# Merging equal neighbouring strips in a block that several experts share

## The chip, the core and the metric

The kernel runs on one core of one Trainium2 chip. The metric is the device time of one execution in microseconds (us), the median of three runs. Times of the trace are those of one profiled execution.

## The reference

The reference computes two transformer blocks on 1024 tokens and 256 context tokens of width 1024, all in float32. The change touches the last part only, the mixture of experts. Cut to that part:

```python
def _moe_ffn(h, router_w, router_b, w1, w3, w2, sw1, sw3, sw2):
    scores = jax.nn.sigmoid((h @ router_w).astype(f32))      # 1024 tokens, 64 experts
    ...                                                      # groups limit the choice
    _, idx = lax.top_k(sel, TOP_K)                           # 8 experts for each token
    wts = jnp.take_along_axis(scores, idx, axis=1)
    wts = wts / jnp.sum(wts, -1, keepdims=True) * ROUTED_SCALE
    ...
    def body(acc, blk):                                      # a block of rows of one expert
        tok, wt, e = blk
        xb = h[tok]
        hid = jax.nn.silu(xb @ w1[e]) * (xb @ w3[e])         # 1024 -> 2 x 256
        return acc.at[tok].add(wt[:, None] * (hid @ w2[e]).astype(f32)), None
    ...
    return routed.astype(h.dtype) + shared
```

## The kernel before, in words

The kernel goes through stages with a gate between them, at which every engine waits. The expert stage is the last but one; the class `blocks` (L3015) writes its instructions for all engines.

*Blocks and strips.* A block is 128 rows, a row being one token for one expert. Experts are sorted by their number of tokens, and each gets a fixed capacity from the list `CAPS`, counted in strips of 32 rows (15, 12, 11, then 9 down to 2), in the order of `TURN`, which alternates a large one and a small one. That makes 316 strips, which fill 79 blocks (`q`) without gaps, so a block can hold strips of up to three experts. `whose` (L3024) names the owner `i` of each strip. What a block computes is laid out before the run; which expert stands behind owner `i` is read at run time.

*Parts.* `self.parts[q]` (L3031) lists the pieces in which TensorE works on block `q`: an owner and a slice of 32, 64 or 128 rows. One size `n` is chosen for the whole block: the largest of 1, 2 and 4 strips at which no piece has two owners. `self.rows[q]` (L3033) gives each owner's whole range of rows in the block; scatters and the waits for them go by it.

*One block on TensorE.* `turn_x` (L3082) transposes the gathered rows with 8 matmuls against the identity (L3088). `up` (L3091) multiplies them by the owner's weights: 8 steps `k` over the width of 1024, and in each step one matmul for each part with 512 moving columns (L3100). A part of 32 rows is a matmul with a stationary tile of 128 x 32, which takes 32 of the array's 128 columns and writes 32 of the 128 partitions of a PSUM bank; the parts of a block write different partitions. `turn_h` (L3103) transposes the hidden rows (L3108), and `down` (L3111) has 4 steps (2 halves of the output, 2 halves of the hidden width), again with one matmul for each part (L3120). Each float32 matmul of the program appears in the trace as two weight loads and two matmul records, two passes over the same columns.

*Order.* For each `q`, TensorE's queue has up(q), turn_h(q-1), turn_x(q+1), down(q-1). ScalarE and VectorE evict what it writes (L3172, L3143, L3178, L3185, L3150) and compute the gated activation (L3192, L3157).

*Transfers.* SyncE loads an expert's weights, 3 MB, into one of 6 slots (L3046), each after the `down` of the block that last used the slot. GpSimd issues, for each `q`, the gather of block q+3 (L3056) and then the scatter of block q-1 (L3067), which adds rows into memory. A scatter has one piece for each owner in the block, and the first piece of an owner waits until all pieces of the owner before it have landed.

A second phase for experts that overflow their capacity (`rest`) follows; its blocks have one owner each, and with these inputs it isn't run. Then a last stage adds and normalises (L3273).

Of the kernel before, what the change touches and what calls it, by code (L numbers as in the profile page):

```python
# [269 lines left out]
def program(nc, A, B, out, ar, ps, sems, known, pe, dve, act, pool, sp):  # L270
# [2352 lines left out]
    def moe_sparse(m2):  # L2623
# [391 lines left out]
        class blocks:  # L3015
# [3 lines left out]
            def __init__(self, S, q0, turns, word, counts, ld, st):  # L3019

                self.S, self.q0, self.q1, self.ld, self.st = S, q0, q0 + sum(turns) // 4, ld, st
                self.n, self.j = len(turns), word
                self.points = lambda: [c.of(S) for c in counts]
                whose = [i for i, n in enumerate(turns) for _ in range(n)]  # L3024
                self.last = {i: q0 + n // 4 for n, i in enumerate(whose)}
                self.parts = {}
                for q in range(q0, self.q1):
                    own = whose[4 * (q - q0):4 * (q - q0) + 4]
                    n = max(m for m in (1, 2, 4) if all(len(set(own[c:c + m])) == 1 for c in range(0, 4, m)))
                    parts = [(own[c], slice(32 * c, 32 * (c + n))) for c in range(0, 4, n)]  # L3030
                    self.parts[q] = parts  # L3031
                assert max(turns) <= 13 or turns[0] == max(turns) <= 16
                self.rows = {q: [(i, slice(min(r.start for j, r in self.parts[q] if j == i), max(r.stop for j, r in self.parts[q] if j == i)))  # L3033
                                 for i in sorted({j for j, r in self.parts[q]})] for q in self.parts}
                self.of = {i: [(q, n) for q in self.rows for n, piece in enumerate(self.rows[q]) if piece[0] == i] for i in range(self.n)}
# [471 lines left out]
```

## Time and profile before

| | |
|---|---|
| median of 3 runs | 5055.07 us (5054.98 to 5059.33) |
| the profiled execution's own time | 5059.33 us |
| its span, first to last instruction | 5057.5 us |
| mean granted TensorE clock | 0.911 of full |
| TensorE matmuls busy | 4293.7 us, 85% of the span |
| TensorE weight loads busy | 2406.0 us, 48% |
| VectorE, ScalarE, GpSimd busy | 1984.6, 1360.4, 520.9 us |
| expert stage on TensorE | 3975 to 4961 us |

PE is TensorE's matmul side and PEld its weight loads, which overlap matmuls. Busy time is the time in which at least one instruction of a kind runs: several matmuls beside each other are counted once. "Idle before" is the idle time of the engine just before an instruction, with what ended it; "issue" means that the profile shows nothing that was waited for.

### The profile page before, as it was taken

How to read it: one execution, taken by the hardware profiler on the slowest of the kernel's cores; microseconds unless marked ns; L12 is line 12 of the kernel's file. 1: busy time of each engine (PE TensorE's matmuls, PEld its weight loads, DVE VectorE, ACT ScalarE, POOL GpSimd, SP SyncE). 2: the span in 40 equal slices, each digit the busy share in tenths (PEclk: the TensorE clock that was granted, in tenths of full speed). 3: DMA queues.
4: the chain of work that ended last, by engine and by line, in shares of the span. 5: the costliest groups of instructions: out<-in, count | busy, mean ns of one | idle time of the engine just before them, and what ended most of it. 6: DMA issues, size and time to landing. Idle time of an engine off the chain costs nothing. (4 is left out here: it accounts for less than half of the span.)

```text
span 5057.5 us, 68248 instructions
## 1 busy us (share of the span) xinstructions
PE 4293.7 (85%) x27634; PEld 2406.0 (48%) x27634; DVE 1984.6 (39%) x4148; ACT 1360.4 (27%) x3110; POOL 520.9 (10%) x564
## 2 busy tenths in 40 slices
PE   6998799999997999999987626787688899999992
PEld 2454466644444665444456515676235343333331
DVE  1631556613515663321026576665345111111115
ACT  2111545511115553111024333332032111111110
POOL 0000000000000000000000001221003322222220
PEclk8999889999998999999988857988798899999996
DMA  4011000120210004311110030000303688889884
GB/s 184 21 62 67 5 14 14 71 84 27 64 65 5 14 14 163 117 51 67 67 61 2 2 97 2 3 3 2 108 0 125 263 259 275 276 296 337 303 262 131
DMA packets 147952, 503.23 MB, mean 100 GB/s; under 512 B 22721, under 2 KB 71474, under 8 KB 134194
## 3 DMA queue, kind: packets, MB, share of 16 engines
q1 hardware_dynamic: 110338, 377.80, 20.0%
q0 software_dynamic: 37296, 120.99, 9.1%
q8 instruction: 224, 3.67, 0.3%
q14 instruction: 94, 0.77, 0.0%
HBM read 402.42 MB, written 96.32 MB: 99 GB/s over the span
## 5 line engine op out<-in xcount | busy, mean ns | idle before, releaser
L697 PE MATMUL banks<-arena 128*128 128x512 f32 (+1 forms) x2928 | 1108.2, 540 | 16.5 <-DMA arena<-in_w_in 10.8
L697 PEld LDWEIGHTS banks<-arena 128*128 128x128 f32 x2928 | 559.0, 191 | 564.0 <-issue 522.8
L3100 PE MATMUL banks<-arena 128*32 128x512 f32 (+2 forms) x2896 | 560.5, 594 | 3.1 <-DMA arena<-in_experts 2.3
L884 PE MATMUL banks<-arena 128*128 128x512 f32 (+1 forms) x896 | 373.5, 571 | 23.4 <-DMA arena<-y_d 17.7
L1248 PE MATMUL banks<-arena 96*128 96x512 f32 (+1 forms) x800 | 376.9, 554 | 11.7 <-ACT arena L1351 10.0
L3100 PEld LDWEIGHTS banks<-arena 128*32 128x32 f32 (+2 forms) x2896 | 197.8, 130 | 356.9 <-issue 354.2
L1298 DVE TENSOR_REDUCE arena<-banks 128x1 f32<-128x512 f32 (+1 forms) x400 | 238.1, 595 | 242.6 <-PE banks L1248 241.1
L3120 PE MATMUL banks<-arena 128*32 128x512 f32 (+2 forms) x1448 | 296.3, 615 | 1.3 <-ACT arena L3178 1.3
L884 PEld LDWEIGHTS banks<-arena 128*128 128x128 f32 x896 | 171.6, 193 | 218.6 <-issue 213.3
L3067 POOL DMA_INDIRECT r_d<-arena x125 | 181.4, 1451 | 702.5 <-DMA r_d<-arena 278.3
L3157 DVE SCALAR_TENSOR_TENSOR arena<-arena,banks 128x256 f32<-128x256 f32 x79 | 38.1, 482 | 533.9 <-ACT arena L3192 533.9
L1256 PEld LDWEIGHTS banks<-arena 128*128 128x128 f32 x1312 | 171.7, 143 | 154.0 <-issue 123.3
L1351 ACT ACTIVATE arena<-banks,arena 128x512 f32<-128x512 f32 (+1 forms) x400 | 239.3, 606 | 15.9 <-DVE arena L1307 2.8
L1256 PE MATMUL banks<-arena 128*128 128x128 f32 x1312 | 214.0, 277 | 0.1
L1357 ACT ACTIVATE arena<-banks 128x256 f32<-128x256 f32 (+1 forms) x272 | 131.8, 484 | 289.5 <-PE banks L1256 289.3
L1269 PE MATMUL banks<-arena 128*64 128x128 f32 x2624 | 191.9, 283 | 17.5 <-DVE arena L1312 13.4
L896 DVE SCALAR_TENSOR_TENSOR arena<-banks,arena 128x512 f32<-128x512 f32 (+1 forms) x56 | 39.9, 712 | 385.1 <-PE banks L884 385.1
L715 ACT ACTIVATE arena<-banks 128x512 f32<-128x512 f32 (+1 forms) x94 | 51.4, 547 | 514.2 <-PE banks L697 514.2
L723 ACT ACTIVATE arena<-banks 128x512 f32<-128x512 f32 (+3 forms) x95 | 50.5, 532 | 465.9 <-PE banks L697 460.5
L804 DVE SCALAR_TENSOR_TENSOR arena<-arena 128x1296 f32<-128x1296 f32 (+1 forms) x120 | 171.2, 1427 | 4.3
L1269 PEld LDWEIGHTS banks<-arena 128*64 128x64 f32 x2624 | 142.5, 138 | 57.4 <-DVE arena L1312 26.5
L3192 ACT ACTIVATE arena<-banks 128x256 f32<-128x256 f32 x79 | 30.5, 386 | 508.3 <-PE banks L3100 508.3
(507 smaller groups left out, 5658.4 us busy)
## 6 DMA issues: line engine op xcount, KB each, us to landing
arena<-in_experts SPq DMA_DIRECT2D x64, 3072.0 KB, 12.9
arena<-in_ada_w SPq DMA_DIRECT2D x12, 2048.0 KB, 7.6
arena<-in_w_in SPq DMA_DIRECT2D x19, 1024.0 KB, 5.7
arena<-in_w_mod SPq DMA_DIRECT2D x8, 2048.0 KB, 17.9
arena<-in_w_in SPq DMA_DIRECT2D x7, 2048.0 KB, 8.9
arena<-in_w_out SPq DMA_DIRECT2D x6, 2048.0 KB, 10.6
arena<-in_w_mod SPq DMA_DIRECT2D x8, 1024.0 KB, 5.2
u<-arena POOLq DMA_DIRECT2D x28, 256.0 KB, 2.3
```

The lines of the kernel that those rows point to most:

```text
L697: i = e.matmul(self.out_of(n), lhs, rhs, start=k == 0, stop=k == KT - 1)
L804: e.scalar_tensor_tensor(z[:, lo:hi], a[:, lo - 15 + j:hi - 15 + j], reg(cw + 2 * j + ft, 1), z[:, lo:hi], ALU.mult, ALU.add).then_inc(Vn. ...
L884: i = e.matmul(bank(n % 4)[:, 0:nn], w[:, q, :], H[:, q, t0:t0 + nn], start=q == 0, stop=q == KT - 1)
L1248: op = e.matmul(bank(q)[:, 0:P * jn], QT[:, h, P * ti:P * ti + P], KTt[:, h, P * j0:P * (j0 + jn)], start=True, stop=True)
L1256: op = e.transpose(bank(3 + q)[:, P * j:P * j + P], pr[n % 2][:, P * (j0 + j):P * (j0 + j) + P], ident)
L1269: op = e.matmul(b[64 * (h % 2):64 * (h % 2) + 64, 0:P], V[:, j, 64 * h:64 * h + 64], ptr[n % 4][:, P * j:P * j + P], start=j == 0, stop=j ...
L1298: e.tensor_reduce(c[:, q:q + 1], bank(q)[:, 0:P * jn], AX.X, ALU.max).then_inc(Vn.hit(), 1)
L1351: e.activation(pr[n % 2][:, P * j0:P * (j0 + jn)], bank(q)[:, 0:P * jn], ACT.Exp, bias=c[:, 3:4], scale=SM, accum_out=c[:, 4 + q:5 + q]).t ...
L1357: e.activation(ptr[n % 4][:, P * j0:P * (j0 + jn)], bank(3 + q)[:, 0:P * jn], ACT.Copy).then_inc(Sn.hit("turn", n, q), 1)
L3067: e.indirect_dma_start(r_d, bass.IndirectOffsetOnAxis(ap=lists[rows.start][0:rows.stop - rows.start, q, 0:1].bitcast(U32), axis=0), og[(q ...
L3100: op = e.matmul(ABK[(q - q0) % 2][rows, :], xT[(q - q0) % 2][:, P * k:P * k + P][:, rows], weights[:, i % SLOTS, 512 * k:512 * k + 512], s ...
L3120: op = e.matmul(OBK[rows, 512 * n:512 * n + 512], hT[(q - q0) % 2][:, P * f:P * f + P][:, rows], weights[:, i % SLOTS, o:o + 512], start=f ...
```

## The change

The size of a piece is now chosen for each position in the block instead of once for the block. Going from strip 0 to 3, the code takes the largest of 1, 2 and 4 strips that begins at a multiple of its own size and has one owner, and goes on behind it. A block with owners a, a, a, b is cut into 64, 32 and 32 rows and one with a, b, b, b into 32, 32 and 64, where both were four pieces of 32 rows before.

```diff
                 for q in range(q0, self.q1):
-                    own = whose[4 * (q - q0):4 * (q - q0) + 4]
-                    n = max(m for m in (1, 2, 4) if all(len(set(own[c:c + m])) == 1 for c in range(0, 4, m)))
-                    parts = [(own[c], slice(32 * c, 32 * (c + n))) for c in range(0, 4, n)]
+                    own, c, parts = whose[4 * (q - q0):4 * (q - q0) + 4], 0, []
+                    while c < 4:
+                        n = max(m for m in (1, 2, 4) if c % m == 0 and own[c:c + m] == [own[c]] * m)
+                        parts.append((own[c], slice(32 * c, 32 * (c + n))))
+                        c += n
                     self.parts[q] = parts
```

## Rows read from the trace of the kernel before

**Rows 1.** Busy time in the expert stage (stretch in us; PEclk is the granted clock).

```profile
core 0: us, PE busy (x) PEld busy (x) DVE busy (x) ACT busy (x) POOL busy (x), PEclk, DMA share, GB/s
3975.00:4961.00 986.00, 938.35 (x5125) 384.73 (x5126) 146.14 (x235) 148.55 (x314) 254.46 (x199) 0.97 0.86 284
```

**Rows 2.** Waits of TensorE, 3975 to 4961 us: total, times, longest.

```profile
PE banks L3088 <- DMA arena<-h_d,arena: 44.6, 8, 7.5
```

**Rows 3.** Groups of matmuls by shape, 3975 to 4961 us (xcount | busy us, mean ns).

```profile
L3100 PE MATMUL banks<-arena 128*128 128x512 f32 x592 | 263.4, 598 | 3.1 <-DMA arena<-in_experts 2.3 <-DVE arena L3143 0.8
L3100 PE MATMUL banks<-arena 128*32 128x512 f32 x1920 | 212.0, 593 | 0.0
...
L3100 PE MATMUL banks<-arena 128*64 128x512 f32 x384 | 85.0, 595 | 0.0
```

**Rows 4.** Order of time, matmuls and weight loads, 4497 to 4509 us (start, length).

```profile
4497.67 3.65 PE L3120 MATMUL banks<-arena 128*64 128x512 f32 x16
4500.73 0.60 PE L3120 MATMUL banks<-arena 128*64 128x512 f32 x2
4501.25 0.16 PEld L3100 LDWEIGHTS banks<-arena 128*32 128x32 f32 x8 [0.81 <-issue]
4501.26 0.64 PE L3100 MATMUL banks<-arena 128*32 128x512 f32 x4
4501.71 0.13 PEld L3100 LDWEIGHTS banks<-arena 128*32 128x32 f32 x4 [0.30 <-issue]
4507.72 0.61 PE L3100 MATMUL banks<-arena 128*32 128x512 f32 x4
4508.26 0.44 PE L3108 MATMUL banks<-arena 128*128 128x128 f32 x2
```

**Rows 5.** Order of time, matmuls and weight loads, 4402 to 4416 us.

```profile
4402.72 0.44 PE L3108 MATMUL banks<-arena 128*128 128x128 f32 x2
4402.99 1.04 PE L3088 MATMUL banks<-arena 128*128 128x128 f32 x8
4404.87 0.14 PEld L3120 LDWEIGHTS banks<-arena 128*64 128x64 f32 x2 [0.29 <-issue]
4405.30 0.14 PEld L3120 LDWEIGHTS banks<-arena 128*64 128x64 f32 x2 [0.29 <-issue]
...
4414.51 0.38 PE L3108 MATMUL banks<-arena 128*128 128x128 f32 x2
```

**Rows 6.** Order of time, matmuls and weight loads, 4441.8 to 4443 us.

```profile
4441.80 0.61 PE L3120 MATMUL banks<-arena 128*32 128x512 f32 x4
4442.34 0.65 PE L3100 MATMUL banks<-arena 128*64 128x512 f32 x2
...
4442.34 0.20 PEld L3100 LDWEIGHTS banks<-arena 128*64 128x64 f32 x4 [0.84 <-issue]
4442.82 0.14 PEld L3100 LDWEIGHTS banks<-arena 128*64 128x64 f32 x2 [0.28 <-issue]
```

**Rows 7.** Order of time, weight loads, 4418 to 4419 us.

```profile
4418.30 0.13 PEld L3120 LDWEIGHTS banks<-arena 128*32 128x32 f32 x4 [0.30 <-issue]
4418.73 0.13 PEld L3100 LDWEIGHTS banks<-arena 128*32 128x32 f32 x4 [0.30 <-issue]
```

**Rows 8.** Longest waits of GpSimd, 3970 to 4965 us: total, times, longest.

```profile
POOL r_d L3067 <- DMA r_d<-arena: 273.0, 30, 21.1
```

**Rows 9.** Order of time, matmuls around one wait, 4519 to 4541 us.

```profile
4519.71 0.38 PE L3108 MATMUL banks<-arena 128*128 128x128 f32 x2
4525.68 1.97 PE L3088 MATMUL banks<-arena 128*128 128x128 f32 x8 [5.58 <-DMA arena<-h_d,arena]
...
4540.09 0.44 PE L3108 MATMUL banks<-arena 128*128 128x128 f32 x2
```

**Rows 10.** Two stretches of attention and of the mixers, columns as in group 1.

```profile
900.00:1000.00 100.00, 94.98 (x771) 64.92 (x769) 64.49 (x179) 55.05 (x153) 0.00 (x0) 1.00 0.11 37
3300.00:3400.00 100.00, 81.82 (x1865) 71.56 (x1862) 61.60 (x139) 34.57 (x74) 22.31 (x30) 0.88 0.01 3
```

## The prediction

> **What bounds the kernel now.** I read the page of the profile first (span, clock, busy time by engine), then cut the span into stretches to find where the changed lines run, then grouped TensorE's instructions in that stretch by shape, and last followed single slots of matmuls and weight loads in order of time. The changed lines only act in the expert stage, between 3975 and 4961 us. TensorE is busy 938.35 of its 986 us there [rows 1], and the idle time that it has is nearly all one thing: 44.6 us in 8 waits for gathered token rows [rows 2]. VectorE, ScalarE and GpSimd are far less busy, and the DMA engines, at 0.86, are close but are not what TensorE waits for except in those 8 places. So this stage goes at TensorE's pace, and what the change does to TensorE's matmuls it does to the time.
>
> The groups by shape say how the matmuls run [rows 3]. Every program matmul stands there as two records (two passes over the same 512 columns), so an up projection of one block (8 steps over D) is 16 records if the block has one owner, 32 if it has two halves, 64 if it has four strips. Dividing busy time by blocks: 263.4 us / 37 blocks = 7.12 us at 128 wide, 85.0 / 12 = 7.08 us at 64 wide, 212.0 / 30 = 7.07 us at 32 wide. Four strips cost what one whole block costs, because strips of one width run beside each other: weight loads come in batches of four (or two), one batch each 0.43 us, and the last four matmuls of an up start together at 4507.72 [rows 4, 5]. A step of D is thus two slots of 0.43 us, whatever the split. This is the fact on which everything hangs: **the four-strip split isn't a cost at present.**
>
> **What the change does.** By the list of capacities, 316 quarter blocks make 79 blocks: 37 with one owner, 12 of two halves, 30 with another pattern. Of these 30, 4 have owners a, b, b, c, where nothing can be merged at an even position; 14 are a, a, a, b and become parts of 64, 32, 32 columns; 12 are a, b, b, b and become 32, 32, 64. So 26 blocks go from four parts to three. Each of them has 8 steps in the up projection and 4 in the down projection, so 26 x 12 = 312 steps lose one matmul (two passes and two weight loads: 624 of each). Scatters don't change: their pieces come from the least and greatest row of each owner, which merging leaves alone, and so do gathers, evictions and expert loads. The second phase has whole blocks only.
>
> Taken alone, the removal is worth nothing: the strip removed ran beside three others, in a slot that lasts 0.43 us with or without it.
>
> What is added is a mix of widths inside a step: 64, 32, 32 and then 64 again. What a change of width costs can be seen where one block's down projection ends and another's up begins. From 64 wide to 32: the last two matmuls start at 4500.73, the next weight loads at 4501.25 and their matmuls at 4501.26, so 0.53 us against the 0.43 of a plain slot [rows 4]. From 32 wide to 64: 4441.80 to 4442.34, 0.54 us [rows 6]. Where the width stays 32 across the same two lines, the weight loads go on at 0.43 us (4418.30, 4418.73) with the usual 0.30 us between batches [rows 7]. So a change of width isn't merely 0.1 us dearer: the weights of the next matmul, loaded a slot ahead otherwise, are not loaded until the work before them is through, 0.52 us after its last matmul began. That time is also the useful work of the last slot. The first slot after a change is a bit longer too: 0.46 us at 32 wide (4501.25 to 4501.71), 0.48 at 64 (4442.34 to 4442.82) [rows 4, 6].
>
> In a mixed step of 64, 32, 32 that gives, from matmul start to matmul start: first to second pass of the 64-wide part 0.48, change to 32 wide 0.52, the first to the second pass of both 32-wide parts (these two side by side, so one slot) 0.46, change back to 64 wide 0.52: 1.98 us, where the step had two slots of 0.43, 0.86 us. The order 32, 32, 64 has the same terms. An up projection of 8 steps takes 8 x 1.98 = 15.9 us up to the next instruction instead of 7.0 (4501.26 to 4508.26 [rows 4]); a down projection of 4 steps takes 7.9 instead of 3.6 (4497.67 to 4501.26 [rows 4]). The extra is 8.9 + 4.3 = 13.2 us for a block and **26 x 13.2 = 344 us** in all.
>
> These rows have one weakness: in each, the next tile lies on array columns that the work before it still holds. In a mixed step it wouldn't: the 64-wide part has columns 0 to 63 and the strips have 64 to 127. If the array only holds back a tile that overlaps one in flight, the mixed step is again two slots and the sum is 0. Between 0 and 344 us I take 344, since what the rows show is more than a wait for a busy column: with one width, weights for a column that is still computing are loaded a slot ahead, and with another they are not, so it is the width that holds them back.
>
> The Trainium skill bears on just this point. Its page TensorEngine Tiling (Array Packing), section Tiling Modes, says that tiles of one mode work independently, but that a change of the mode, and not only of the tile, drains TensorE. The rows agree wherever they show a change; no row has one onto free columns. By that rule the sum is the 344 us, without it 0.
>
> **What comes back.** The 8 waits for gathered rows (44.6 us [rows 2]) are waits of a queue that is late: GpSimd issues each gather behind scatters that wait for one another, 273.0 us in 30 waits [rows 8]. All 8 lie behind mixed blocks. In 7 of them at least 8.9 us are added between the issue of the gather and its use, more than the longest wait (7.5 us); in one it is only a down projection, 4.3 us against a wait of 5.95. So about 43 us go. Each wait also leaves a slow stretch: the block with the wait of 5.58 us takes 4519.71 to 4540.09, 20.4 us, where its neighbour takes 4402.72 to 4414.51, 11.8 us; 20.4 less 11.8 less 5.6 leaves 3.0 us, with transposes at 1.97 instead of 1.04 us [rows 5, 9]. The others are up to 7.5 us long and some below 3 us, so I estimate 2 us for each of the 8, 16 us. That makes 59 us; I take 58 as coming back, and the ends are 0 and 61 (44.6 + 16).
>
> **The sum** is 344 - 58 = +286 us. The profiled execution took 5059.33 us (span 5057.5), 4.3 us over the median of 5055.07; the difference applies to either, and on the median it gives **5341 us**.
>
> **The rivals.**
> - Free columns run on (not slower). A tile of another width on columns that nobody holds starts at once, as strips of one width do. For it: four strips start together now [rows 4], and no row shows a change onto free columns. Against it: the weights that aren't loaded ahead [rows 4, 6]. Price: no added slot, no saved one, 5055 us. It decides from the point where 32-wide matmuls start within some ten ns of a pass of the 64-wide part. Chance 0.13, nearly all of it within the measurement.
> - In order without the drain. The widths run one after the other, but the next weights are loaded ahead: two more slots of 0.43 in each of 312 steps, 268 us, less 58: 5265 us. Against it: no change of width in the trace goes without the added time. Chance 0.05.
> - Drained and with a lower clock. With half of the array at rest and a drain twice in each step, the granted clock of the mixed blocks might fall from the 0.97 of this stage [rows 1] to the 0.88 of a stretch of narrow tiles [rows 10]. The 26 blocks have 26 x 23.8 = 619 us of matmuls, so (0.97 / 0.88 - 1) x 619 = 63 us more: 5404 us. Against it: another stretch with 64-wide tiles, at 95% busy, has 1.00 [rows 10], and a mixed block leaves TensorE no idle stretch. Chance 0.06. A full fall to 1.2 GHz in them (619 us more, near 5960 us) I give 0.01.
> - A gain of over 0.2% (10 us) has no source: fewer instructions on an engine whose queue isn't what it waits for. Chance 0.01, and it stands in for the unforeseen.
>
> **How the numbers follow.** Forecast 0.75, the rivals as given. The measurement of this kernel can tell some 0.2%, 10 us. The range takes in the rival without drain (5265), the forecast with nothing coming back (5399) and the one with the lower clock (5404), and some 15 us beyond for the terms read to 0.01 us in 312 steps (0.04 us a step is 12 us): 5250 to 5420 us. It leaves out the rival at 5055, the full fall of the clock and the gain, 0.15 together. Slower: 0.75 + 0.05 + 0.06 + 0.01 = 0.87; within 0.2%: 0.12; faster: 0.01.
>
> **What will show it.** In the groups by shape, 64-wide records of the up line rise from 384 to 800 and 32-wide ones fall from 1920 to 1088. If the forecast holds, an up projection of a mixed block takes 15.9 us and its down 7.9; weight loads there come in batches of two (one part, two passes) with more than 0.8 us before a batch of the other width; the stage takes some 1272 us instead of 986; the waits for gathered rows fall from 44.6 us to under 5. If instead a mixed up takes 7 us, the first rival holds. If it takes about 13.7 us (16 added slots), the second. The prediction is wrong above all if a change of width only waits for overlapping columns, and by some tens of us if the waits stay or the clock moves.

## The result, and the profile after

The changed kernel takes 5346.22 us, the median of 4 runs (5338.52 to 5348.86); the kernel before takes 5056.99 us beside it (5054.98 to 5059.33). The ratio is 1.057, with a 95% interval of 1.0551 to 1.0588. The forecast was 5341 us in a range of 5250 to 5420.

The profiled execution after took 5378.2 us (span 5376.3), 32 us over the median. It has one wait of 33.11 us ahead of the expert stage, in the shared expert, which none of the other profiled kernels shows. This is TensorE there, in order of time (start, length, what it did, the idle time before and what ended it):

```profile
3957.57 6.26 PE L2959 MATMUL banks<-arena 128*128 128x512 f32 x8 [33.11 <-ACT arena L2985]
```

What ScalarE waited for, the profile doesn't say. So the two traces are compared within the expert stage only, where the changed lines are. Line numbers are 2 higher after the change: up is L3102, down L3122, the two transposes L3090 and L3110.

The expert stage after, busy time by engine (columns as in [rows 1]):

```profile
4014.00:5282.00 1268.00, 1263.51 (x4502) 407.70 (x4502) 146.84 (x236) 150.11 (x315) 254.74 (x199) 1.00 0.68 221
```

It was 986 us long in [rows 1] and is 1268 us now; TensorE is busy for nearly all of it, at a granted clock of 1.00 (2.4 GHz) where it had 0.97. The groups by shape in this stretch, to be read against [rows 3]:

```profile
L3102 PE MATMUL banks<-arena 128*64 128x512 f32 x800 | 313.5, 606 | 0.0
L3102 PE MATMUL banks<-arena 128*128 128x512 f32 x592 | 264.8, 600 | 3.2 <-DMA arena<-in_experts 2.4 <-DVE arena L3145 0.8
L3102 PE MATMUL banks<-arena 128*32 128x512 f32 x1088 | 247.2, 602 | 0.0
...
L3090 PE MATMUL banks<-arena 128*128 128x128 f32 x624 | 80.9, 273 | 0.0
```

The 128-wide blocks cost what they did (264.8 us, 263.4 before). The narrow shapes of the up line have 416 records fewer (1888, 2304 before) and cost 560.7 us in place of 297.0. The last row shows that no transpose waits for gathered rows any more, where [rows 2] had 44.6 us.

Where the time lies inside a block is seen in the order of time on TensorE, matmuls alone, around the first two mixed blocks:

```profile
4049.66 15.95 PE L3102 MATMUL banks<-arena 128*64 128x512 f32 x48
4065.54 0.44 PE L3110 MATMUL banks<-arena 128*128 128x128 f32 x2
...
4070.22 15.95 PE L3102 MATMUL banks<-arena 128*32 128x512 f32 x48
...
4087.35 8.01 PE L3122 MATMUL banks<-arena 128*64 128x512 f32 x24
4095.29 7.13 PE L3102 MATMUL banks<-arena 128*128 128x512 f32 x16
```

An up projection has 48 records in place of 64 and takes 4065.54 - 4049.66 = 15.88 us, against 7.00 in [rows 4]. A down projection takes 4095.29 - 4087.35 = 7.94 us, against 3.59. (A merged row is named after its first shape: block 3 begins 64 wide, block 4 32 wide.) The weight loads of the first of these blocks show the cause:

```profile
4053.63 0.19 PEld L3102 LDWEIGHTS banks<-arena 128*64 128x64 f32 x2 [0.84 <-issue]
4054.63 0.14 PEld L3102 LDWEIGHTS banks<-arena 128*32 128x32 f32 x4 [0.81 <-issue]
4055.61 0.19 PEld L3102 LDWEIGHTS banks<-arena 128*64 128x64 f32 x2 [0.84 <-issue]
4056.62 0.14 PEld L3102 LDWEIGHTS banks<-arena 128*32 128x32 f32 x4 [0.81 <-issue]
```

Two loads for the 64-wide part, then a gap of 0.81 us, four for the two strips, then 0.84 us, and again: a step lasts 4055.61 - 4053.63 = 1.98 us. Before, the loads of a block came every 0.43 us with gaps of 0.29 or 0.30 us ([rows 5, 7]). Here the part in columns 0 to 63 and the strips in 64 to 127 never share a column, and still the next weights wait until the other width is through. That decides what the rows of before had left open.

### The profile page after: what moved, and what is told of

It is laid out like the page before. It is cut to its first block and busy times, and to the rows that moved or that the text cites. A ratio compares the mean times of both kernels' runs of the same rounds, so it can differ in the third digit from the quotient of the medians.

```text
span 5376.3 us, 67000 instructions
## 1 busy us (share of the span) xinstructions
PE 4617.0 (86%) x27010; PEld 2429.1 (45%) x27010; DVE 1984.1 (37%) x4148; ACT 1363.1 (25%) x3110; POOL 521.9 (10%) x564
## 5 line engine op out<-in xcount | busy, mean ns | idle before, releaser
L3102 PE MATMUL banks<-arena 128*32 128x512 f32 (+2 forms) x2480 | 798.4, 603 | 3.2 <-DMA arena<-in_experts 2.4
L3102 PEld LDWEIGHTS banks<-arena 128*32 128x32 f32 (+2 forms) x2480 | 218.9, 137 | 565.5 <-issue 562.7
L3122 PE MATMUL banks<-arena 128*32 128x512 f32 (+2 forms) x1240 | 400.1, 602 | 1.3 <-ACT arena L3180 1.3
L3122 PEld LDWEIGHTS banks<-arena 128*32 128x32 f32 (+2 forms) x1240 | 104.7, 137 | 239.7 <-issue 238.0
L3152 DVE COPY arena<-banks 128x512 f32<-128x512 f32 x79 | 54.7, 693 | 338.6 <-PE banks L3122 338.6
```

Of the source, the lines that this page charges most:

```text
L3102: op = e.matmul(ABK[(q - q0) % 2][rows, :], xT[(q - q0) % 2][:, P * k:P * k + P][:, rows], weights[:, i % SLOTS, 512 * k:512 * k + 512], s ...
L3122: op = e.matmul(OBK[rows, 512 * n:512 * n + 512], hT[(q - q0) % 2][:, P * f:P * f + P][:, rows], weights[:, i % SLOTS, o:o + 512], start=f ...
```

## The experiments

To compare stages apart from what lies around them, I use one length for all kernels: from the start of the first transpose of hidden rows to that of the last one (78 blocks). It was 3993.1 to 4956.8, 963.6 us, before, and 4033.6 to 5275.8, 1242.2 us, with the change.

### A merge takes nothing away: four strips everywhere

```diff
-                    n = max(m for m in (1, 2, 4) if all(len(set(own[c:c + m])) == 1 for c in range(0, 4, m)))
+                    n = 1
```

> The kernel before, with every block cut into four strips of 32 rows, also the 37 blocks of one owner and the 12 of two halves: 1620 matmuls of the program more (3240 passes), and no other width left in the two lines. If strips of one width run beside each other and only a change of width costs, this is worth next to nothing: two more changes of width around the transposes in each of the 37 blocks (about 0.21 us each block, +8 us), and none any more between a down and the next up (about -6 us): +2 us, within 10 us of before. If a matmul costs something for itself (issue, weight load), which is what a merge would save, the time rises by 1620 times that cost: at 0.05 us each 80 us.

Measured: 5067.91 us against 5059.96, ratio 1.002 (0.9995 to 1.0045). The up line alone, by shape:

```profile
L3100 PE MATMUL banks<-arena 128*32 128x512 f32 x5056 | 558.2, 593 | 3.6 <-DMA arena<-in_experts 2.6 <-DVE arena L3143 1.0
```

558.2 us for 79 blocks is 7.07 us for a block, as in [rows 3], with 1620 matmuls of the program more in both projections. A strip beside others costs nothing, so the change had nothing to save. The same length is 985.8 us, 22 more than before: 15 of it is in the waits for gathered rows (59.2 us in 10 waits in this run), about all of the rest in whole blocks, which now take 11.7 us each where they took 11.4.

### The two parts of the price: the slots and the change of width

Two kernels keep the merged parts and change only the order. In the first, each width does all its steps before the other begins. (`widths(q)` groups neighbouring parts of equal width; the down projection is treated alike.)

```diff
-                    for k in range(KT):
-                        for i, rows in self.parts[q]:
+                    for rows_of in self.widths(q):
+                        for k in range(KT):
+                            for i, rows in rows_of:
```

> The changed kernel, but in each mixed block all steps of the 64-wide part are done first and then all steps of the 32-wide parts (or the other way round, in the order of the parts): the same matmuls, with one change of width inside a projection in place of 15 (up) and 7 (down). If both the added slots and the drain cost: an up takes 0.48 + 14 x 0.43 + 0.52 + 0.45 + 14 x 0.43 + 0.52 = 14.0 us, a down 7.1, which is 7.0 + 3.5 = 10.5 us over before instead of 13.05, so 26 x 2.5 = 65 us under the changed kernel, near 5280 us. If the parts only queue in order and a change of width is free, it equals the changed kernel (5346). If parts of different width could run beside each other when their columns are free, it would be near before or the changed kernel, not between them.

Measured: 5270.52 us (5261.98 to 5274.52), 10 us under the expected 5280, ratio to before 1.0413 (1.0394 to 1.0431); the changed kernel has 1.057. The up projection of the first mixed block on TensorE:

```profile
4006.78 14.07 PE L3113 MATMUL banks<-arena 128*64 128x512 f32 x48
4020.79 0.44 PE L3121 MATMUL banks<-arena 128*128 128x128 f32 x2
```

14.01 us, where 14.0 was worked out. In the second, every other step takes its widths in the opposite order, so the same width ends one step and begins the next.

```diff
-                        for i, rows in self.parts[q]:
+                        for i, rows in self.turned(q, k):
```

> The changed kernel, but every second step of a mixed block takes its widths in the opposite order, so that the last width of a step is the first of the next: 8 changes of width in an up in place of 15 and 4 in a down in place of 7, the slots stay as they are. If a change costs its drain of 0.09 us and a longer first slot of 0.02 to 0.05 us: 0.9 us less in an up and 0.4 in a down, 26 x 1.3 = 33 us under the changed kernel, near 5313 us. If a change is free it is the same as the changed kernel; if the drain is all of the cost and the added slots are none, it falls by half of what the change cost, to near 5200 us.

Measured: 5308.77 us (5298.33 to 5318.01), ratio 1.0489 (1.0466 to 1.0512), and for the same up projection:

```profile
4006.40 15.02 PE L3108 MATMUL banks<-arena 128*64 128x512 f32 x48
4021.36 0.44 PE L3116 MATMUL banks<-arena 128*128 128x128 f32 x2
```

14.96 us with 8 changes of width inside, where 15 made 15.88: 0.92 / 7 = 0.13 us each, which is the drain (the next weights are not loaded until the work in flight is through) and the longer first slot (by width it is the same: 1.87 us for 14 changes fewer). Both results rule out the rival "in order without the drain", by which a change of width is free and both kernels would have equalled the changed one, and the one of free columns, by which none of the three would be slower than before. The larger part is not the drain: of the 8.88 us by which an up grew, 16 slots of 0.43, 6.9 us, come from halves of the array that work one after the other.

### It is the mix, not the merge

Here nothing is merged. The 12 blocks of two halves, 64 and 64, are cut into 64, 32 and 32.

```diff
+                    if n == 2:
+                        parts = [parts[0], (own[2], slice(64, 96)), (own[3], slice(96, 128))]
```

> The kernel before with one thing changed: the 12 blocks of two halves, cut into 64 and 64 rows, are cut into 64, 32 and 32. This splits a part where the change merges two, so it adds 144 matmuls where the change removes 312. If the cost is the mix of widths, each of the 12 blocks takes 13.05 us more as the 26 merged ones do: +157 us, less at most 30 us of waits for gathers near these blocks: 5185 to 5215 us. If the cost belonged to merging or to its place, the time would stay near before.

Measured: 5162.45 us (5161.16 to 5172.83), ratio 1.0222 (1.0186 to 1.0257) to 5054.36. That is 108 us more, under the 130 to 160 that I expected. Its waits for gathered rows within the stage:

```profile
PE banks L3090 <- DMA arena<-h_d,arena: 6.3, 1, 6.3
```

The length of the stage is 1068.2 us. Against the 902.1 us of the stage without any such wait (below) that is 166, of which 6.3 us are the wait and some 3 the slow stretch behind it: 157 for 12 blocks, 13.1 each. So the price of a mixed block was right and the return was taken too small: up to 30 us were expected, and 7 of 8 waits went. More matmuls, the same price: the count of matmuls plays no part.

### Up alone

```diff
+                    self.down_parts[q] = [(own[s], slice(32 * s, 32 * s + 32)) for s in range(4)] if len(parts) == 3 else parts
...
-                            for i, rows in self.parts[q]:
+                            for i, rows in self.down_parts[q]:
```

> The changed kernel with the merged parts in the up projections alone; the down projections of the 26 mixed blocks keep four strips. If the cost is so much for each mixed step, the 8 steps of an up keep it and the 4 of a down lose it: 26 x 4.35 = 113 us under the changed kernel, near 5233 us, which is two thirds of the bare cost (26 x 8.8 = 229 us) less the waits that end. If the cost lay in one of the two projections alone (in the weights, or in the rows of a half finished bank), the time would be near 5346 or near 5000.

Measured: 5228.8 us (5227.84 to 5237.21), ratio 1.0345 (1.0314 to 1.0377). The stage is 1132.2 us long, 230.1 over 902.1, so 8.85 us for each of the 26 up projections. The price goes by steps.

### What came back

The forecast let 58 us of waits end. Two kernels take away what makes gathers late: the results of a block are stored as plain rows in a scratch tensor and no scatter waits for another. The routed part is left out of the output.

```diff
-                        if i and self.of[i][0] == (q, n):
-                            for before in self.of[i - 1]:
-                                e.wait_ge(*st.at(S, "r", *before))
                         st.turn(e)
-                        e.indirect_dma_start(r_d, ..., og[(q - q0) % 3][rows, :], None, compute_op=ALU.add)...
+                        e.dma_start(B["s_d"][P * q + rows.start:P * q + rows.stop, :], og[(q - q0) % 3][rows, :])...
```

> The kernel before, but the results of a block are stored as plain rows in a scratch tensor in place of being added to their tokens, so no scatter waits for the scatters of the expert before it (the routed part is left out of the output). This takes away what makes the gathers late. If the 8 waits of before come from that queue, they and the slow stretch behind each end: about 58 us less, near 5000 us. If they come from full DMA engines, most stay.

Measured: 4988.67 us (4985.14 to 4994.72), ratio 0.9874 (0.9841 to 0.9908) to 5054.36. The busy time of the same stretch, from the first transpose of hidden rows to the last:

```profile
3992.90:4895.00 902.10, 901.57 (x5078) 369.13 (x5077) 144.36 (x232) 146.98 (x310) 139.14 (x197) 1.00 0.78 302
```

TensorE is busy for 901.57 of 902.1 us. Before, the same 78 blocks took 963.6 us, so the waits and the slow stretches behind them held 61.5 us; 58 had been taken, with 61 as the upper end. Plain stores are also lighter than adding ones, so this run alone doesn't tell the chain of scatters from full DMA engines; the last experiment does.

> The changed kernel with the same plain stores (the routed part is left out of the output). Its gathers were not late any more, so storing gains little here: near 5340 us. The difference to the kernel before with plain stores is then the bare cost of the widths with nothing coming back: 26 blocks x 13.05 us = 339 us by the rows of the changed kernel (344 in the prediction), where the two kernels with scatters differ by some 285. If the return from the waits was a wrong account, the two differences are the same.

Measured: 5329.18 us (5328.61 to 5336.54), ratio 1.0546 (1.0512 to 1.058). The stage is 1242.2 us long, the same to 0.1 us as with the change and scatters, so with the change nothing waited any more. The bare cost is 1242.2 - 902.1 = 340.1 us, 13.08 for a block (the medians: 5329.18 - 4988.67 = 340.5). The time is 17 us under the changed kernel's all the same. In the profiled executions 9 us of that lie behind the last transpose of hidden rows (91.2 us to the end of the span, against 100.5); the other 8 have no cause shown.

### Can the waits be ended in the kernel before?

> The kernel before with four buffers for gathered rows in place of three, so that each gather is issued one block earlier; the room comes from the expert weights, five slots in place of six. If the 8 waits (44.6 us) are those of gathers queued behind scatters, one block more of lead (11.7 us, the longest wait is 7.5) ends them all, with the slow stretch behind each (about 16 us): 58 us under before, 4999 us. If they are long since the DMA engines are full, most stay: 0 to 20 us. If five slots are too few, TensorE waits for weights in their place, and the time doesn't fall.

```diff
-        xg = [al(1024) for _ in range(3)]
+        LOADS = 5
+        xg = [al(1024) for _ in range(3)] + [reg(6144 * LOADS, 1024)]
...
-                    if q >= q0 + 3:
-                        e.wait_ge(*Tn.at("tx", q - 3))
+                    if q >= q0 + 4:
+                        e.wait_ge(*Tn.at("tx", q - 4))
```

Measured: 5041.99 us against 5059.96, ratio 0.9952 (0.9928 to 0.9976). It is a gain, but a third of what was expected. Five slots of expert weights are enough: TensorE has no wait for weights within the stage. The waits of TensorE for gathered rows in the stage, and those of GpSimd for scatters:

```profile
PE banks L3089 <- DMA arena<-h_d,arena: 33.8, 7, 7.1
```
```profile
POOL r_d L3068 <- DMA r_d<-arena: 345.3, 35, 24.4
```

TensorE waits less and GpSimd more (273.0 us in [rows 8]): one block of lead isn't enough.

> The kernel before with six buffers for gathered rows and six for results in place of three each, in the room of one slot of expert weights (five in place of six). One more gather buffer alone gained 18 us and left waits as long as before. If GpSimd's queue is late in bursts, where three blocks in a row have several owners, the deeper buffers carry it over them: the waits end, about 58 us less, near 5000 us. If it is late on the whole (its waits between scatters are as much as the stage allows), the waits only move to later blocks and the time stays near that of the kernel with four buffers, 5040 us.

```diff
+        LOADS, GATHERS, OUTS = 5, 6, 6
...
-                        e.wait_ge(*Tn.at("tx", q - 3))
+                        e.wait_ge(*Tn.at("tx", q - GATHERS))
```

Measured: 5033.61 us against 5054.36, ratio 0.9957 (0.9938 to 0.9977). The stage is 914.4 us long, 49 us less and nearly without waits, but only 21 us came of it. In order of time, TensorE's last matmuls, GpSimd's last scatter and the first load of the last stage:

```profile
4913.19 3.70 PE L3121 MATMUL banks<-arena 128*128 128x512 f32 x8 [0.75 <-ACT arena L3179]
...
4939.76 1.55 POOL L3068 DMA_INDIRECT r_d<-arena  x1 [5.19 <-DMA r_d<-arena]
4956.54 0.35 SPq L742 DMA_DIRECT2D arena<-in_ln_w  x1
```

TensorE is done at 4916.9, and the last stage begins at 4956.5, when the last scatter has landed. Deep buffers let TensorE run ahead of a chain that isn't faster. The chain is the thing to shorten: each owner's first scatter waits for the owner before it, since both may add to the same token.

> A kernel meant to be faster than both: the strips of before, and two tensors of sums in place of one. Owners with an even number add into the first and those with an odd number into the second, so a scatter waits for the owner two before it and not for its neighbour; the last stage loads both and adds them. The plain stores showed that 62 to 66 us hang on those waits. The added work is one clearing transfer of 6 MB in the routing stage, 8 more loads and 8 more additions of 128 x 1024 in the last stage (1.23 us each, 10 us). If the chain of scatters is the cause: near 5005 us. If two scatters at once only share what one has, the waits stay and the time is that of before plus 10 us.

```diff
-                        if i and self.of[i][0] == (q, n):
-                            for before in self.of[i - 1]:
+                        if i > 1 and self.of[i][0] == (q, n):
+                            for before in self.of[i - 2]:
...
-                        e.indirect_dma_start(r_d, bass.IndirectOffsetOnAxis(...
+                        e.indirect_dma_start((r_d, B["r2_d"])[i % 2], bass.IndirectOffsetOnAxis(...
...
+                e.wait_ge(*ld.at("end", "r2", i))
+                e.tensor_tensor(r, r, r2[i % 3], ALU.add).then_inc(Vn.hit(), 1)
+                e.wait_ge(*Vn.own())
```

Measured: 5006.02 us (5002.21 to 5018.26) against 5053.5, ratio 0.9905 (0.9881 to 0.9929). GpSimd's waits for scatters in the stage:

```profile
POOL r_d L3069 <- DMA r_d<-arena: 112.1, 16, 8.7
```

They fall from 273.0 to 112.1 us. TensorE has no wait for gathered rows between the first block and the last, the stage is 902.1 us long as with plain stores, and of the 61.5 us some 10 go to the additions of the last stage (110.7 us from the last transpose of hidden rows to the end, against 100.7). The scatters add here as before, and over the 902.1 us the DMA engines are busier than before (0.90, against 0.86 over the 963.6 us). So it was the waits between scatters that made gathers late, and not full DMA engines or the price of adding. This kernel beats both.

## Why the prediction was right

*The stage goes at TensorE's pace.* Right for this change. It isn't a rule for every one: with deep queues TensorE's part of the stage is 49 us shorter and the time only 21 us, as the chain of scatters ends after TensorE.

*Removing a strip is worth nothing.* Right: four strips everywhere, 1620 matmuls more, is within 0.45% of before at the far end of its interval, and an up of four strips takes 7.07 us.

*A change of width costs even onto free columns.* This was the step at risk, with 0.13 against it, as every row of before had the next tile on columns still held. The rows after have it on free ones and show the same gaps, 0.81 and 0.84 us. The Trainium skill, TensorEngine Tiling (Array Packing), section Tiling Modes, says that changing the mode drains TensorE whereas tiles of one mode are independent; this case's traces agree in both halves, with 1.98 us for a mixed step and 0.43 for a slot of four strips.

*1.98 us a step, 15.9 and 7.9 us a projection.* Measured 1.98, 15.88 and 7.94 us. The order of the parts inside and the added slots were tried apart: by width an up takes 14.01 us for 14.0. The stage is 63.6 us shorter than with the change by width (65 expected) and 22.9 us in turned order (33 expected), each with one wait for gathered rows left in it (6.7 and 5.8 us) that the changed kernel doesn't have; without these waits it is 70 and 29 us.

*344 us in all.* Measured 340.1 us. Block for block the terms give 26 x (8.88 + 4.35) = 344. The prediction took a mixed projection to cost the same whatever stands next to it, and that is where the other 4 us are. Between two transposes of hidden rows TensorE has one down and then one up. In 3 of these stretches a mixed down ends 64 or 32 wide and a mixed up begins with that width. Against the same stretches with plain stores and no merge they take 12.39 to 12.42 us more, not 13.2. This is TensorE in one of them, with the change:

```profile
4467.88 0.64 PE L3102 MATMUL banks<-arena 128*64 128x512 f32 x1
4468.35 0.59 PE L3122 MATMUL banks<-arena 128*64 128x512 f32 x1
```

The up (L3102) starts in columns 0 to 63 before the last pass of the down (L3122) in columns 64 to 127 has begun. So tiles of equal width run beside each other on free columns, also across two projections, and tiles of unequal width on just these columns do not. In 16 more stretches a change of width at the border has gone, which saves 0.15 us each, and in 4 one has been added.

*58 us come back.* Measured 61.5 us. The account was right in kind, a queue that is late: taking its waits away ended all 8, with plain stores and with two tensors of sums. The one wait that I had left over, 1.6 us, is gone too. What the prediction didn't see is how late the queue is: it treated the 8 waits as gathers that need some us of lead, and one more buffer gained only 18 us of 58, because the chain of scatters takes longer than TensorE's own work: with deep buffers TensorE is done at 4916.9 us and the chain 40 us later. For the forecast that made no difference, as a mixed block slows TensorE by more than the chain is behind.

*The clock.* The rival with a lower clock fell: the stage has 1.00. With half of the array at rest for much of a mixed block, TensorE still has no idle time. Before, the stage had 0.97, with transposes at 1.97 us in place of 1.04 behind a wait [rows 5, 9]; plain stores, which end the 8 waits and leave the matmuls as they are, have 1.00.

*The sum.* The forecast was +286 us, and the medians differ by 5346.22 - 5056.99 = 289.2 us. That they agree to 3 us is in part luck. In the profiled executions the stage grew by 1242.2 - 963.6 = 278.6 us, which is 340.1 less 61.5, so the two terms were together 7 us too high. The other 10 us or so have no cause shown. Ahead of the stage, where all kernels do the same, the profiled ones differ by more than that: they reach the first transpose of hidden rows anywhere from 3990.4 to 4004.5 us (the changed one at 4033.6, with its wait of 33.11). The chances given add up to 1.01, as the 0.01 for a gain was not taken from another.

## What to carry to other kernels

Narrow tiles of one width that lie beside each other in the array are as good as one wide tile, so merging neighbours saves nothing there. Mixing widths inside a step is dear: the widths run one after the other, and each change drains. Where two widths can't be avoided, finish one before the other starts (14.0 us against 15.9 for an up projection), or keep them all at the narrower width (7.0 us). And when an engine slows down, look for waits that end with it: here 61.5 us of 340 came back, and a kernel that stays at the narrower width can win them too, by a shorter chain of scatters, less 10 us for its additions.

## What the runs showed of the hardware that was not expected

Stores that add into memory one after another form a chain that deeper buffers don't shorten: with six buffers on each side GpSimd's waits for scatters rose from 273.0 to 372.0 us and the stage's end came 40 us after TensorE was done; two tensors in turn cut them to 112.1 us. The kernel before also varies more from run to run (5036.88 to 5077.85 us over the 14 runs beside the first four experiments) than those without such waits (5328.61 to 5336.54 us with plain stores and the change); that the waits are what varies wasn't tried.
